# Storing 96 of 128 rows of an expert's output tile, with the last 32 on condition, and rings of 3 and 5 slots

**Profiler page.** How to read it: one execution, slowest core, us unless ns; L and a number is a source line. 1 busy time by engine, 2 the same in 40 slices (tenths; PEclk the granted TensorE clock), 3 DMA queues, 4 the chain that set the end, 5 groups by cost and what they waited for, 6 DMA issues and landing times.

```text
span 1317.8 us, 20964 instructions
## 1 busy us (share of the span) xinstructions
PE 1166.0 (88%) x7438; PEld 908.9 (69%) x7438; DVE 640.4 (49%) x1440; ACT 445.1 (34%) x980; POOL 613.9 (47%) x673
## 2 busy tenths in 40 slices
PE   5699998999989888897969889999998999999946
PEld 2498896867754555696757677777777776888812
DVE  2606892133246477445826864555443222222567
ACT  0723432333345467435712222222222222222212
POOL 4043433323220253001067766767666666777773
PEclk9799999999899979898989999999998999999968
DMA  8723226654410000250249999999999999232696
GB/s 263 238 69 90 75 78 223 194 150 150 130 35 1 1 17 1 86 172 33 74 150 376 399 399 379 399 398 399 380 384 367 395 401 363 99 109 101 224 340 210
DMA packets 133063, 275.09 MB, mean 209 GB/s; under 512 B 25916, under 2 KB 66040, under 8 KB 132704
## 3 DMA queue, kind: packets, MB, share of 16 engines
q1 hardware_dynamic: 90736, 169.66, 36.4%
q0 software_dynamic: 27968, 52.18, 12.1%
q10 hardware_dynamic: 14256, 51.91, 9.9%
HBM read 280.50 MB, written 63.85 MB: 261 GB/s over the span
## 4 chain that ended last, share of the span: by engine, by line
PE 74%; issue 7%; DMA 6%; DVE 5%; ACT 5%; POOL 3%; DVEq 0%; POOLq 0%; SPq 0%; ACTq 0%
PE bank L1705 25%; PE bank L1716 12%; PE bank L1264 6%; PE bank L1266 6%; PE bank L1265 6%; PE bank L1390 3%; PE bank L1466 2%; DMA got<-out_rows,y_index 2%; DMA w_stage<-in_w_ada 1%; POOL x_slots L912 1%; PE bank L1510 1%; PE bank L1290 1%; DMA x_slots<-h_rows,x_index 1%; ACT hf L979 1%; DMA out_rows<-out_stage 1%
## 5 line engine op out<-in xcount | busy, mean ns | idle before, releaser
L1705 PEld LDWEIGHTS bank<-x_t,w_gu 128*128 128x128 f32 x3168 | 376.1, 196 | 100.9 <-issue 100.0
L1705 PE MATMUL bank<-x_t,w_gu 128*128 128x128 f32 x3168 | 382.8, 280 | 44.2 <-issue 31.6
L912 POOL DMA_INDIRECT x_slots<-h_rows,x_index x256 | 255.6, 998 | 177.5 <-issue 77.4
L1226 ACT COPY out_stage<-bank 128x512 f32<-128x512 f32 x198 | 115.8, 585 | 267.6 <-PE bank L1716 264.8
L1264 PE MATMUL bank<-h_hi,w_hi 128*128 128x288 f32 x608 | 187.2, 308 | 4.9 <-DVE h_lo L1792 2.1
L1716 PE MATMUL bank<-w_d,hid 128*128 128x512 f32 x396 | 188.1, 598 | 2.1 <-DVE hid L2095 2.1
L1265 PE MATMUL bank<-h_lo,w_hi 128*128 128x288 f32 x608 | 183.1, 301 | 0.0
L1266 PE MATMUL bank<-h_hi,w_lo 128*128 128x288 f32 x608 | 182.9, 301 | 0.0
L2095 DVE TENSOR_TENSOR hid<-sg,bank 128x128 f32<-128x128 f32 x99 | 28.4, 287 | 289.3 <-PE bank L1705 282.0
L912 POOL DMA_INDIRECT x_slots<-h_rows,more_index x140 | 139.7, 998 | 54.2 <-issue 42.2
L2087 DVE STREAM_TRANSPOSE x_t<-x_slots 128x1024 f32<-128x1024 f32 x99 | 122.6, 1238 | 33.4 <-DMA x_slots<-h_rows,x_index 32.7
(11 more groups left out here) (320 smaller groups left out, 1442.1 us busy)
## 6 DMA issues: line engine op xcount, KB each, us to landing
w_gu<-in_w_e_gate SPq DMA_DIRECT2D x99, 512.0 KB
w_gu<-in_w_e_up SPq DMA_DIRECT2D x99, 512.0 KB
w_d<-in_w_e_down SPq DMA_DIRECT2D x99, 512.0 KB
out_rows<-out_stage ACTq DMA_DIRECT2D x99, 512.0 KB
w_stage<-in_w_ada SPq DMA_DIRECT2D x48, 512.0 KB, 5.8
w_stage<-in_w_in SPq DMA_DIRECT2D x29, 512.0 KB, 3.8
w_stage<-in_w_out SPq DMA_DIRECT2D x8, 512.0 KB, 4.3
x_slots<-h_rows,x_index POOLq DMA_INDIRECT x256
```

The lines of the kernel that those rows point to most:

```text
L912: nc.gpsimd.indirect_dma_start(x_slots[:, n % 3, QUARTER * g:QUARTER * g + QUARTER], None, quarters, bass.IndirectOffsetOnAxis(ap=index[:, ...
L1226: nc.scalar.copy(out_stage[:, n % 2, 512 * c:512 * c + 512], bank[4 + 2 * (n % 2) + c][:, :])\
L1705: ins = mm(to, w_gu[:, s, m, k, :], x[:, :, k, :], start=(k == 0), stop=(k == KD - 1))
```

**Starting point.**

| | before |
|---|---|
| median of 3 executions, us | 1307.91 (1306.91 to 1319.03) |
| the profiled execution, us | 1319.57 |
| its span in the trace, us | 1317.8 |
| PE busy, share of span | 88% |
| DVE, ACT, POOL busy | 49%, 34%, 47% |
| granted TensorE clock, mean | 0.95 |
| DMA, mean over the span | 209 GB/s |

**Computes.**

```python
s = jax.nn.sigmoid((t @ w_router[l]).astype(jnp.float32))
_, sel = lax.top_k(s + b_router[l].astype(jnp.float32), TOP_K)          # TOP_K = 8
g = jnp.take_along_axis(s, sel, axis=-1)
g = g / jnp.sum(g, axis=-1, keepdims=True) * ROUTED_SCALE
gates = jnp.sum(jax.nn.one_hot(sel, N_EXPERTS, dtype=jnp.float32) * g[..., None], axis=1).astype(t.dtype)
out = (jax.nn.silu(t @ w_s_gate[l]) * (t @ w_s_up[l])) @ w_s_down[l]
...
    a = jnp.einsum('nd,edf->nef', t, w_e_gate[l, es])
    u = jnp.einsum('nd,edf->nef', t, w_e_up[l, es])
    hid = jax.nn.silu(a) * u * gates[:, es, None]
    out = out + jnp.einsum('nef,efd->nd', hid, w_e_down[l, es])
```

**Modification.**

- Tile n below 64 stores rows 0 to 95 always. Rows 96 to 127 are stored by a second DMA, with a condition on a register: that the expert has more than 96 tokens. The counts come from five more matmuls (a row of 64 counts), which DVE copies to SBUF and ACT loads tile by tile. Spare tiles store 128 rows as before.
- Rows 96 to 127 of the 64 tiles in out_rows are filled with zeros by 16 DMAs of SP, ahead of the first block of w_out. Their source is a part of log_ms that DVE clears in the prologue.
- The output ring has 3 slots, the gather ring 5.

```diff
--- before.py
+++ after.py
@@ -29,7 +29,10 @@
 SLOTS = P
 N_MORE = NT * TOP_K // (SLOTS + 1)
 QUARTER = D // 4
-N_GOT = 6
+N_GOT = 5
+OUT_RING = 3
+KEPT = 96
+N_FILLS = 16
 EARLY_LEVELS = 4
 PE_LEVELS = 2
 SUMS_PER_TILE = 3
@@ -356,6 +359,8 @@
         two_idents = la("two_idents", [P, N_EXPERTS])
         b_rows = la("b_rows", [P, N_EXPERTS])
         got = la("got", [P, N_GOT, D])
+        out_third = la("out_third", [P, 1, D])
+        tile_count = la("tile_count", [1, N_EXPERTS], I32)
         late.close()
         h_stage = acc
         split.close()
@@ -413,6 +418,7 @@
             sem("over_ready"), sem("more_full"), sem("more_taken"), sem("sel_ready"))
         more_spread, more_ready, more_expert_ready = sem("more_spread"), sem("more_ready"), sem("more_expert_ready")
         y_index_ready, y_gate_ready = sem("y_index_ready"), sem("y_gate_ready")
+        count_ready, zeros_ready, filled = sem("count_ready"), sem("zeros_ready"), sem("filled")
         h_rows_out, x_cleared = sem("h_rows_out"), sem("x_cleared")
         gu_in = [sem(f"gu_in{i}") for i in range(3)]
         d_in = [sem(f"d_in{i}") for i in range(3)]
@@ -420,7 +426,7 @@
         x_t_ready, gate_full, up_full, sg_ready, hid_ready, down_full, out_taken = (
             sem("x_t_ready"), sem("gate_full"), sem("up_full"), sem("sg_ready"), sem("hid_ready"), sem("down_full"),
             sem("out_taken"))
-        out_rows_in = [sem(f"out_rows_in{i}") for i in range(2)]
+        out_rows_in = [sem(f"out_rows_in{i}") for i in range(OUT_RING)]
         got_in = [sem(f"got_in{i}") for i in range(N_GOT)]
         got_read, diag_ready, pe_sum_full, pe_sum_used = (
             sem("got_read"), sem("diag_ready"), sem("pe_sum_full"), sem("pe_sum_used"))
@@ -597,6 +603,12 @@
             d = (PE_LEVELS * t + j) * P
             return w_gu[:, (N_TILES - 1) % 3].rearrange("p m k f -> p (m k f)")[:, d:d + P]
 
+        def out_tile(n):
+            return out_stage[:, n % OUT_RING, :] if n % OUT_RING < 2 else out_third[:, 0, :]
+
+        def stores_of(ring, tiles):
+            return 16 * sum(2 if n < N_EXPERTS else 1 for n in range(ring, tiles, OUT_RING))
+
         def turn_bank(i):
             return bank[(6, 4, 5)[i % 3]]
 
@@ -665,10 +677,18 @@
             w_ada = io["w_ada"][0].rearrange("(k p) e -> p k e", p=P)
             w_in = io["w_in"][0].rearrange("(k p) e -> p k e", p=P)
             w_out = io["w_out"][0].rearrange("(k p) e -> p k e", p=P)
+            zeros = log_ms[KEPT:, 0:512]
+            fill_rows = out_rows[0:N_EXPERTS * SLOTS, :].rearrange("(e r) (h c) -> r e h c", r=SLOTS, h=2)[KEPT:]
             for i, item in enumerate(stage_order):
                 if i >= 4:
                     before, n_before = stage_order[i - 4]
                     sp.wait_ge(w_lo_ready if before == "w" else ada_rows, n_before + 1)
+                if item == ("w", N_IN):
+                    sp.wait_ge(zeros_ready, 1)
+                    for f in range(N_FILLS):
+                        sp.dma_start(fill_rows[:, 8 * (f // 2):8 * (f // 2) + 8, f % 2, :],
+                                     zeros.unsqueeze(1).broadcast_to([P - KEPT, 8, 512]))\
+                            .then_inc(filled, 16)
                 dst = w_stage[:, i % 4]
                 s = w_in_s[i % 4]
                 kind, n = item
@@ -924,10 +944,11 @@
                 gather(N_EXPERTS + o, more_index[:, :, o:o + 1])
 
             pool.wait_ge(y_index_ready, 1)
+            pool.wait_ge(filled, 16 * N_FILLS)
             for i, (t, j) in enumerate(YS):
                 n = tokens(t)[1]
-                for half in range(2):
-                    pool.wait_ge(out_rows_in[half], 16 * len(range(half, N_TILES - j, 2)))
+                for ring in range(OUT_RING):
+                    pool.wait_ge(out_rows_in[ring], stores_of(ring, N_TILES - j))
                 wait_got_free(pool, i)
                 nc.gpsimd.indirect_dma_start(
                     got[0:n, i % N_GOT, :], None, out_rows[0:(N_TILES - j) * SLOTS, :],
@@ -1117,6 +1138,8 @@
                     nc.scalar.activation(c_sq, o_t[:, MIX["c"] + key[0], :], ACT.Square).then_inc(c_squared, 1)
                 elif kind == "root":
                     i = key[0]
+                    if i == 0:
+                        act.wait_ge(filled, 16 * N_FILLS)
                     act.wait_ge(rstd_ready, 1 + i)
                     act.wait_ge(means_full, 2 + i)
                     step = ("means", i)
@@ -1219,14 +1242,25 @@
 
             def out(n):
 
+                ring = out_rows_in[n % OUT_RING]
+                if n == 0:
+                    act.wait_ge(count_ready, 1)
+                    act.wait_ge(filled, 16 * N_FILLS)
+                if n < N_EXPERTS:
+                    count = act.value_load(tile_count[0:1, n:n + 1], min_val=0, max_val=NT)
                 for c in range(2):
                     act.wait_ge(down_full, 2 * n + c + 1)
-                    if c == 0 and n >= 2:
-                        act.wait_ge(out_rows_in[n % 2], 16 * (n // 2))
-                    nc.scalar.copy(out_stage[:, n % 2, 512 * c:512 * c + 512], bank[4 + 2 * (n % 2) + c][:, :])\
+                    if c == 0 and n >= OUT_RING:
+                        act.wait_ge(ring, stores_of(n % OUT_RING, n))
+                    nc.scalar.copy(out_tile(n)[:, 512 * c:512 * c + 512], bank[4 + 2 * (n % 2) + c][:, :])\
                         .then_inc(out_taken, 1)
                 act.wait_ge(out_taken, 2 * n + 2)
-                act.dma_start(out_rows[SLOTS * n:SLOTS * n + SLOTS, :], out_stage[:, n % 2, :]).then_inc(out_rows_in[n % 2], 16)
+                if n < N_EXPERTS:
+                    act.dma_start(out_rows[SLOTS * n:SLOTS * n + KEPT, :], out_tile(n)[0:KEPT, :]).then_inc(ring, 16)
+                    act.dma_start(out_rows[SLOTS * n + KEPT:SLOTS * n + SLOTS, :], out_tile(n)[KEPT:SLOTS, :],
+                                  cond=count > KEPT).then_inc(ring, 16)
+                else:
+                    act.dma_start(out_rows[SLOTS * n:SLOTS * n + SLOTS, :], out_tile(n)).then_inc(ring, 16)
 
             for n in range(N_TILES + 1):
                 if n < N_TILES:
@@ -1634,7 +1668,10 @@
             ins.then_inc(place_full, 1)
             for t in range(5):
                 n = tokens(t)[1]
-                ins = mm(bank[3][0:N_EXPERTS, 0:1], chosen[0:n, t, :], ones[0:n, 0:1], start=(t == 0), stop=(t == 4))
+                mm(bank[3][0:N_EXPERTS, 0:1], chosen[0:n, t, :], ones[0:n, 0:1], start=(t == 0), stop=(t == 4))
+            for t in range(5):
+                n = tokens(t)[1]
+                ins = mm(bank[3][0:1, 320:320 + N_EXPERTS], ones[0:n, 0:1], chosen[0:n, t, :], start=(t == 0), stop=(t == 4))
             ins.then_inc(more_full, 1)
             for t in range(5):
                 c0, n = tokens(t)
@@ -1821,6 +1858,7 @@
                 if kind == "norm":
                     if t == 0:
                         dve.wait_ge(rstd_ready, 1)
+                        v.memset(log_ms[:, 0:512], 0.0).then_inc(zeros_ready, 1)
                     else:
                         split_low(dve, v, 0)
                     normed(o_t, hf, 0, range(t, 4 if t == 0 else KD + 1))
@@ -2097,6 +2135,7 @@
             def count_over():
 
                 dve.wait_ge(more_full, 1)
+                v.tensor_copy(tile_count[:, 0:N_EXPERTS], bank[3][0:1, 320:320 + N_EXPERTS]).then_inc(count_ready, 1)
                 for q in range(4):
                     ins = v.tensor_scalar(over[:, q:q + 1], bank[3][0:N_EXPERTS, 0:1], SLOTS * (q + 1.0), None, ALU.is_gt)
                 chain(ins)
```

**Forecast.** Transfers were taken as the limit where the change acts, with some 45 us to win at most. Stores -15, memset and matmuls +1, gather ring +4, third output slot -1 made -11 us: 1297 us, range 1286 to 1307.

**Outcome.** Run time went up by 1.4%.

| | before | after |
|---|---|---|
| median, us (10 executions each) | 1311.55 | 1330.79 |
| lowest to highest, us | 1306.91 to 1319.57 | 1323.84 to 1337.64 |
| the profiled execution, us | 1319.57 | 1326.98 |
| its span, us | 1317.8 | 1324.9 |

The ratio is 1.0141 (95% interval 1.0106 to 1.0177): the change makes the kernel 18.5 us slower (0.0141 x 1311.55). All ratios here are of fast executions: four of the 29 of the kernel before that ran beside the experiments were slow, over 1.5% above the fastest, and are left out of them.

The account below looks back on a forecast made before the run.

Parts of the forecast that it names:

- the zero fills add 8.4 MB in a stage that leaves the DMA engines nearly idle, so nothing: Stage with nearly idle DMA engines: the fills' 8.4 MB of added traffic were put at no cost.
- The strongest way to the other side: Tile loop: most experts over 96 or costly conditional stores, ring stalling 2 us in last eight tiles; 1322 us, slower 0.06.
- The saved stores: Expert tiles, store queue: 32 rows less are worth 0.33 us; 46 tiles saved take 15 us off the path.
- its step from 11 loaded spare tiles to 18 experts over 96 tokens: Queue q1's bytes: about 11 spare tiles loaded weights, so perhaps 18 experts exceed 96 tokens.
- the gather ring: At the end, one gather takes 9.39 us to land; one slot less delays a few of 40, about 4 us.
- the output ring: Output stores: the third slot gives perhaps 1 us back.

**Why the prediction was wrong.**

The prediction was 1297 us, 11 us faster than the 1307.91 us known then for the kernel before; measured were 1330.79 against 1311.55 us, slower by a ratio of 1.0141 (18.5 us).

**The step that failed: "the zero fills add 8.4 MB in a stage that leaves the DMA engines nearly idle, so nothing".** The cause of the slowdown is where these fills stand in SP's queue. They are issued just ahead of the load of the first weight block of the output projection (w_out); ACT casts that block before it copies the last input projection out of PSUM, and it works in order. The 16 fills held SP's queue for 33 us, the block landed 16 us after its issue, ACT waited 20.2 us for it, and PE stood 16.3 us behind ACT. With the same fills issued just behind that block, nothing else changed, the loss is gone: ratio to before 0.9999 (0.9963 to 1.0036) instead of 1.0141, or 18.6 us (some 12 to 25 by the two intervals). With the fills alone added to the kernel before, in their place ahead of the block, it took 1337.03 us against 1315.38 (ratio 1.0201, 1.0136 to 1.0266). That the engines had room was right: with the fills behind the block PE was busy for 68.40 us from 325 to 400 us, at a DMA share of 0.76, and before for 68.41 us at 0.31; with the fills ahead of it, for 54.20 us. But the prediction named no window for its idle engines, and the fills were issued from 328 to 361 us, when a load with a waiting consumer had to pass through the same queue. The prediction asked how many bytes the engines had room for, not who stands behind them. The strongest way to the other side that it named (most experts over 96, or conditional stores that cost as much as they save, with a stalling ring) was another one: 44 of 64 conditional stores were left out.

The Trainium skill, on the page "DMA: Bandwidth & Descriptors", section "Two DMAs through the same engine are not ordered", says that within one queue of one DMA engine descriptors start in order. The trace agrees: issued behind the fills, the w_out block took 15.95 us to land, while the weight blocks of the kernel before took 4.3 us by the median between 326 and 400 us. That alone does not tell the order in the queue from engines that were busy (DMA share 0.98 from 344 to 361 us).

**The saved stores: right mechanism, size too large.** Forecast were 46 tiles at 0.33 us, 15 us. The store queue moved 46.14 MB instead of 51.91, that is 44 tiles; the forecast came close, though its step from 11 loaded spare tiles to 18 experts over 96 tokens was a guess. In single traces the stretch from the first expert tile to the last weight load is 375.8 to 377.1 us in three kernels that store every row, and 363.7 to 367.3 us in the three with conditional stores, so the tiles gain 8.5 to 13.4 us. In timed executions, with the fills moved and the rings of before, the kernel was 6.7 us faster (ratio 0.9949, 0.9918 to 0.998). Part of what the tiles gain is not seen at the end: the stretch behind the last weight load is 272.0 to 274.2 us in those three, and 266.1 and 268.5 us in the two with the stores and rings of before. What lengthens it was not tested.

**The rings: direction as forecast, size not settled.** 4 us of loss were put on the gather ring and 1 us of gain on the output ring, 3 us of loss together. With 5 gather slots alone the kernel took 1319.03 us against 1315.38 (ratio 1.0035, 1.0001 to 1.0069), 4.6 us at the middle and hardly clear of nothing. Both rings back to their old sizes, in the kernel with the fills moved, gave 1308.72 instead of 1315.31 us; by the scatter of the executions I estimate 3 to 10 us for the two. The third output slot was not tried alone, so its gain isn't known.

**The sum.** By the middles of the ratios: fills ahead of the block 18.6, rings 6.6, stores -6.7, together 18.5 us, which is the 18.5 measured. Since the three are taken from the same ratios, the sum had to close and proves nothing; it shows the shares, and the first is the one that stands well clear of the noise.

**What to carry to other kernels.**

Bytes put into a stretch with room for them are not free when a load behind them in the same queue has a consumer that works in order. Before a bulk transfer is placed, look up the next load of that queue, the instruction that waits for it, and what that engine's program does behind the wait; here moving 16 issues behind one load was worth 18.6 us. And a wait that is never seen in a profile, since its load always came early, is a deadline all the same.

**What the runs showed of the hardware.**

The fills moved at about half the rate of the weight loads. DMA share in tenths and GB/s of the changed kernel in 40 slices from 345 to 357 us:

```profile
DMA  9998999999999999999999999899999999999999
GB/s 213 299 362 302 425 396 360 375 311 261 234 203 232 218 191 212 205 212 198 205 205 218 212 205 218 184 205 205 198 219 205 212 205 198 198 218 253 198 198 212
```

Behind the tenth slice, the DMA engines are 0.8 to 1.0 busy and move 184 to 253 GB/s, some 210 in the mean, against 385 to 392 GB/s at a share of 1.01 to 1.02 while weights stream. A fill reads 32 partitions (96 to 127) in rows of 2 KB, so the engines were occupied longer than 8.4 MB suggested. That they write to DRAM is hardly the reason: the store queue of before, which writes whole tiles there, moved 51.91 MB in packets that took 9.9% of 1317.8 us, by my estimate 398 GB/s. The Trainium skill, on the page "SBUF — State Buffer", section "Door 1: The DMA port swizzle (why `[64,N]` ≈ `[32,N]`)", says that the rate depends on how many of 16 ports the partitions reach, and by its table partitions 96 to 127 reach eight. Half the rate agrees with that, but row size and port count were not taken apart here: a source over all 128 partitions wasn't tried.

An issue whose condition fails is cheap on ACT. The rows of the changed kernel for the 96 rows that are always stored and for the conditional rest (duration in ns, least, median, most):

```profile
L1259 ACTq DMA_DIRECT2D out_rows<-out_stage x43: 322/323/397, 701.6 to 1067.2; - x43
...
L1260 ACTq FUSED_REGOPS  x64: 157/157/169, 702.1 to 1067.5; - x64
L1260 ACTq MOVE out_rows<-out_stage x43: 37/38/38, 702.3 to 1067.7; - x43
L1260 ACTq DMA_DIRECT2D out_rows<-out_stage x43: 102/103/672, 702.3 to 1067.8; - x43
```

The median of 103 ns is that of a store left out. Over all 64 tiles, 44 conditional issues took 102 to 115 ns, as many as the bytes say were left out; of the other 20, 18 took 333 to 338 ns and two 672 and 702 ns, no less than the 323 of an unconditional one. Two register operations on the same line (157 and 38 ns) come on top for every tile.
